# Sparse tiles routed first, with part of their row gathers beside the dense tiles' routing; gates of equal experts added by the DMA

## The chip, the cores and the metric

One core of a Trainium2 chip runs the whole program. The metric is the device time of one execution in microseconds, less is better. Engines are named as the profile names them: PE (TensorE), DVE (VectorE), ACT (ScalarE), POOL (GpSimd), SP (SyncE). SP and POOL issue the DMAs that matter here; POOL alone issues the indirect ones, whose row or element addresses come from an index tile.

## The reference, cut to what matters

The layer ends in a mixer of 128 x 128 = 16384 single-neuron experts (PEER). Each of 1056 tokens picks 16 experts in each of 8 heads:

```python
s1, s2 = scores of the two half queries against 128 keys each
v1, i1 = lax.top_k(s1, 16);  v2, i2 = lax.top_k(s2, 16)
cand = (v1[..., :, None] + v2[..., None, :]).reshape(L, 8, 256)
best, flat = lax.top_k(cand, 16)
expert = row * 128 + col                 # from i1, i2 and flat
gate = softmax(best)
act = gelu(einsum('lhkd,ld->lhk', u_tab[expert], xr))
out = einsum('lhk,lhkd->ld', gate * act, v_tab[expert])
```

One token can pick the same expert in several heads; its gates then add up. Everything before the mixer (norms, a Mamba-2 scan, stick-breaking attention) is not touched by the change and takes the first 1072 us.

## The kernel before

Tokens are 9 tiles of 128 (the last has 32). Two ways of computing the mixer run side by side:

- **Dense** for tiles 0 to 5 (768 tokens): PE computes the hidden values of all 16384 experts for all 768 tokens (128 steps of 128 experts, u times x, kept in `scratch_hidden`), and then multiplies gate times hidden by all rows of v. The gate matrix `scratch_gates` (16384 x 768) is zeroed first, and the 768 x 128 gates are put into it by 768 indirect DMAs ("scatters", L1585), each with 128 single elements: one slot of one tile.
- **Sparse** for tiles 6 to 8: the u and v rows of each picked expert are gathered by 288 indirect DMAs ("gathers", L1632, 128 rows of 8 KB, 1 MB each). DVE makes the dot product (`dot`, L1643), ACT the gelu and the gate (L1652, L1657), DVE adds coefficient times v row (`add`, L1666). Six buffers (`BUFS`) hold gathered rows; a gather waits until the row six units before it is added (`consumed`).

Four stages follow each other, each ended by a barrier of all engines:

1. `retrieval_phase` (1072 to 1330 us): scores and the top 16 of each half.
2. `routing_phase` (1330 to 2016 us): PE makes 80 of the dense hidden steps from weights split in advance. DVE routes the tiles in the order 0 to 8 (`tile`), and after the next tile `merge` runs for a dense one: 128 instructions (L1806) that replace each gate by the sum of all gates of the same expert of that token, so that scatters which hit the same element write the same value. POOL issues 350 scatters from step 17 on (`route_scatters`); each head of a tile waits for the head before it to land (`scattered`). At the end SP packs the routes of tile 8 (`routes_packed_at`).
3. `hidden_phase` (2016 to 2502 us): the last 46 hidden steps, with weights split by ACT and DVE (L1475), 104 units of the sparse way spread over the steps (`uses`), and 150 scatters.
4. `value_phase`: two passes of 128 steps (three dense tiles each) over the v rows; 268 scatters, spread over the first 122 steps, and 80 units lie beside the first pass (2502 to 3072 us), 104 units beside the second (3072 to 3720 us). SP loads the gates of the second pass only when all scatters of its tiles have landed (L1975).

Within a step POOL's order is: gathers of the step, then scatters of the step. DVE's order in stage 3 is: split of the next weights, `add` of the step before, `dot` of this step; ACT computes the sparse gelus of step j between the two halves of step j+1, so that PE, ACT, DVE and POOL are tied to each other through `landed`, `dotted`, `coef_ready` and `consumed`. How many gathers, units and scatters a stage has is set by hand in the constants at the top of the file.

Of the kernel before, what the change touches and what calls it, by code (L numbers as in the profile page):

```python
# [7 lines left out]

# [8 lines left out]
F32 = mybir.dt.float32  # L17
# [6 lines left out]
P = 128  # L24
# [44 lines left out]
ROUTE_ORDER = tuple(range(TILES))  # L69
# [3 lines left out]
BUFS = 6  # L73
# [3 lines left out]
SAME_ROWS = 8  # L77
EXP_AT = (3, 7, 18, 29, 40, 51, 62, 73, 77)
SCATTER_FROM, ROUTE_SCATTERS = 17, 350
HIDDEN_SCATTERS = 500  # L80
HIDDEN_UNITS, FIRST_PASS_UNITS = 104, 80
# [1175 lines left out]
def retrieval_phase(nc, t, x_hi, x_lo, w_q, keys, top_v, top_i, zeros, zeroed):  # L1257
# [4 lines left out]
    with phase(nc, "retrieve") as (sb, ps, sem, blk):  # L1262
        w_raw = sb("w_raw", [P, DC, P])
        w_hi, w_lo = sb("w_hi", [P, 2, DC, P], F32R), sb("w_lo", [P, 2, DC, P], F32R)
        key_tile = sb("key_tile", [P, 2, KEYS])
        query = sb("query", [P, 2, TOK])
        scores = sb("scores", [P, 2, TILES, KEYS])
        rest = sb("rest", [P, TILES, KEYS])
# [3 lines left out]
        early = Hidden(nc, t, sb, ps, sem, x_hi, x_lo, 0, EARLY_RETRIEVE, acc)  # L1272
# [7 lines left out]
        with blk as block:  # L1280
            @block.sync
            def _(sp):
                credit(sp, lo_ready, 1)

                def pair(i):
                    for u in range(2):
                        sp.wait_ge(lo_ready, 2 * i + u + 1)
                        sp.dma_start(w_raw[:], w_q[bass.ds(2 * i + u, 1)].rearrange("a p k m -> p (a k) m")).then_inc(w_landed, 16)
                        sp.wait_ge(scored, 6 * i + 3 * u + 3)
                        sp.dma_start(key_tile[:, u], keys[bass.ds(2 * i + u, 1)].rearrange("a p n -> (a p) n")).then_inc(k_landed[u], 16)  # L1290
# [24 lines left out]
            def _(act):  # L1315
# [3 lines left out]
                def split_high(i, u):  # L1319
                    act.wait_ge(w_landed, 32 * i + 16 * u + 16)  # L1320
                    act.wait_ge(projected, 6 * i + 3 * u + 3)
                    nc.scalar.activation(w_hi[:, u], w_raw[:], ACT.Copy).then_inc(hi_ready, 1)
# [71 lines left out]
            def _(dve):  # L1394
                dve.wait_ge(cleared, 2)

                def split_low(i, u):
                    dve.wait_ge(hi_ready, 2 * i + u + 1)
                    nc.vector.tensor_tensor(w_lo[:, u], w_raw[:], w_hi[:, u].bitcast(F32), ALU.subtract).then_inc(lo_ready, 1)
# [35 lines left out]
class Hidden:  # L1435


    def __init__(self, nc, t, sb, ps, sem, x_hi, x_lo, base, tiles, acc=None):
        self.nc, self.t, self.x_hi, self.x_lo, self.base, self.tiles = nc, t, x_hi, x_lo, base, tiles
        self.raw = sb("u_raw", [P, 2, DC, P])  # L1440
        self.hi, self.lo = sb("u_hi", [P, 2, DC, P], F32R), sb("u_lo", [P, 2, DC, P], F32R)
        self.out = sb("hidden_out", [P, 2, ND, NBD])
# [43 lines left out]
class ReadyHidden(Hidden):  # L1486
# [3 lines left out]
    def __init__(self, nc, t, sb, ps, sem, x_hi, x_lo, base, tiles):  # L1490
# [4 lines left out]
        self.acc = ps("hidden", [P, ND, 512])  # L1495
# [8 lines left out]

    def multiply(self, pe, j, n):
# [4 lines left out]
        project(self.nc, self.acc[:, n, :NBD], self.hi[:, j % 2], self.lo[:, j % 2], self.x_hi, self.x_lo, n, NBD).then_inc(self.products, 1)  # L1510
# [36 lines left out]
class Routes:  # L1547


    def __init__(self, nc, ctx, consts):  # L1550
# [7 lines left out]
        self.merged = sb("merged", [P, DENSE_TILES, HK])  # L1558
        self.packed_gate, self.packed_at = sb("packed_gate", [P, SAMPLE]), sb("packed_at", [P, SAMPLE], U32)
        self.routed = ctx.enter_context(nc.semaphore("routed"))  # L1560
        self.merged_ready = ctx.enter_context(nc.semaphore("merged_ready"))
# [4 lines left out]
class Scatter:  # L1566
# [11 lines left out]
    def issue(self, pool, count):  # L1578
        for i, h, k in self.units[self.done:self.done + count]:
            slot = h * TOPK + k  # L1580
            if k == 0:
                pool.wait_ge(self.routes.merged_ready, HK * (i + 1))
                if h:
# [3 lines left out]
                                    self.routes.merged[:, i, slot:slot + 1], None).then_inc(self.routes.scattered[i], 16)  # L1587
# [3 lines left out]
class Sparse:  # L1591
# [84 lines left out]
def routing_phase(nc, consts, t, x_hi, x_lo, top_v, top_i, routes, scatter, mixed, zeroed):  # L1676
# [3 lines left out]
    with phase(nc, "route") as (sb, ps, sem, blk):  # L1680
        wide_buf = sb("wide_buf", [P, 2, HK * TOPK])
        cand = wide_buf[:, 0].rearrange("p (h i j) -> p h i j", h=PEER_HEADS, i=TOPK)
        rest = wide_buf[:, 1].rearrange("p (h n) -> p h n", h=PEER_HEADS)
        found = wide_buf[:].rearrange("p s (a i) -> p s a i", i=TOPK)
        best_v, best_i = sb("best_v", [P, PEER_HEADS, TOPK]), sb("best_i", [P, PEER_HEADS, TOPK], U32)
        half_i, half = sb("half_i", [P, 2, PEER_HEADS, TOPK], U32), sb("half", [P, 2, HK])
        rows, expert = sb("rows", [P, 2, HK]), sb("expert", [P, DENSE_TILES, HK])
        same = mixed[:, 1, :SAME_ROWS * HK].rearrange("p (s k) -> p s k", s=SAME_ROWS)
# [5 lines left out]
        step, maxed, exp_done, ids_landed = sem("step"), sem("maxed"), sem("exp_done"), sem("ids_landed")  # L1694
        exps = [EXP_AT[i] for i in range(TILES)]
        route_scatters = [0] * SCATTER_FROM + spread_evenly(ROUTE_SCATTERS, EARLY_ROUTE - SCATTER_FROM)
        with blk as block:
            @block.sync
            def _(sp):
                sp.dma_start(routes.token_ids[:], t["token_ids"]).then_inc(ids_landed, 16)  # L1700
                early.load(sp, 0)
                early.load(sp, 1)
                for j in range(EARLY_ROUTE):
                    if j + 2 < EARLY_ROUTE:
                        early.load(sp, j + 2)
                    for n in range(ND):
                        early.store(sp, j, n)
                sp.wait_ge(routes.routed, TILES)
                for a in range(GROUPS):
                    rows_a, cols_a = slice(SAMPLE * a, SAMPLE * a + SAMPLE), slice(SAMPLE * a, SAMPLE * a + SAMPLE)  # L1710
                    sp.dma_start(routes.packed_gate[rows_a], routes.gate[:SAMPLE, TILES - 1, cols_a]).then_inc(routes.packed, 16)
                    sp.dma_start(routes.packed_at[rows_a], routes.at[:SAMPLE, TILES - 1, cols_a]).then_inc(routes.packed, 16)
# [3 lines left out]
            def _(act):  # L1716
                for j in range(EARLY_ROUTE):
                    for n in range(ND):
                        early.activate(act, j, n)
                    for i in range(TILES):  # L1720
                        if exps[i] == j:
# [11 lines left out]
            def _(pool):  # L1733
                pool.wait_ge(zeroed, 16 * ZERO_DMAS)
                for j in range(EARLY_ROUTE):
                    scatter.issue(pool, route_scatters[j])

            @block.vector
            def _(dve):
# [8 lines left out]
                def tile(i, at):  # L1748
                    n = tokens_of(at)
# [4 lines left out]
                                                 halves[:, :, 1].unsqueeze(2).to_broadcast(shape), ALU.add))  # L1754
                    sums = cand[:n].rearrange("p h i j -> p h (i j)")
                    for h in range(PEER_HEADS):
                        last = nc.vector.max(best_v[:n, h, :8], sums[:, h])
                    link(last)
                    for h in range(PEER_HEADS):
                        nc.vector.max_index(best_i[:n, h, :8], best_v[:n, h, :8], sums[:, h])  # L1760
                    for h in range(PEER_HEADS):
                        last = nc.vector.match_replace(rest[:n, h], best_v[:n, h, :8], sums[:, h], LOWEST)
                    link(last)
                    for h in range(PEER_HEADS):
                        last = nc.vector.max(best_v[:n, h, 8:], rest[:n, h])
                    link(last)
                    nc.vector.tensor_tensor(shifted[:n], best_v[:n], best_v[:n, :, :1].to_broadcast([n, PEER_HEADS, TOPK]),
                                            ALU.subtract).then_inc(maxed, 1)
                    for h in range(PEER_HEADS):
                        last = nc.vector.max_index(best_i[:n, h, 8:], best_v[:n, h, 8:], rest[:n, h])  # L1770
                    link(last)
                    nc.vector.tensor_scalar(half_i[:n, 0], best_i[:n], 4, None, ALU.logical_shift_right)
                    link(nc.vector.tensor_scalar(half_i[:n, 1], best_i[:n], TOPK - 1, None, ALU.bitwise_and))
                    link(nc.vector.tensor_copy(half[:n], half_i[:n].rearrange("p a h k -> p a (h k)")))
                    wide = [n, HK, TOPK]
                    for s in range(2):
                        last = nc.vector.tensor_tensor(found[:n, s], half[:n, s].unsqueeze(2).to_broadcast(wide),
                                                       iota[:n, :TOPK].unsqueeze(1).to_broadcast(wide), ALU.is_equal)
                    link(last)
                    for s in range(2):  # L1780
                        by_head = found[:n, s].rearrange("p (h k) i -> p h k i", h=PEER_HEADS)
                        last = nc.vector.tensor_tensor(by_head, by_head, places[:, :, s].unsqueeze(2).to_broadcast(shape), ALU.mult)
                    link(last)
                    link(nc.vector.tensor_reduce(rows[:n], found[:n], AX.X, ALU.add))
                    dve.wait_ge(exp_done, i + 1)
                    nc.vector.tensor_reduce(total[:n], shifted[:n], AX.X, ALU.add)
                    if at < DENSE_TILES:
                        link(nc.vector.scalar_tensor_tensor(expert[:n, at], rows[:n, 1], float(KEYS), rows[:n, 0], ALU.mult, ALU.add))
                    else:
                        link(nc.vector.scalar_tensor_tensor(routes.at[:n, at], rows[:n, 1], float(KEYS), rows[:n, 0], ALU.mult, ALU.add))  # L1790
                    link(nc.vector.reciprocal(total[:n], total[:n]))
                    if at < DENSE_TILES:
                        nc.vector.scalar_tensor_tensor(routes.at[:n, at], expert[:n, at], float(DENSE),
# [4 lines left out]
                    held(dve, routes.routed, i + 1, passed)  # L1798

                def merge(i):  # L1800

                    for slot in range(HK):
                        row = same[:, slot % SAME_ROWS]
                        if i or slot >= SAME_ROWS:
                            dve.wait_ge(routes.merged_ready, HK * i + slot - SAME_ROWS + 1)
                        nc.vector.scalar_tensor_tensor(row, expert[:, i], expert[:, i, slot:slot + 1], routes.gate[:, i],  # L1806
                                                       ALU.is_equal, ALU.mult,
                                                       accum_out=routes.merged[:, i, slot:slot + 1]).then_inc(routes.merged_ready, 1)

                dve.wait_ge(ids_landed, 16)  # L1810
                for i, at in enumerate(ROUTE_ORDER):
# [449 lines left out]
```

## Time and profile before

| | us |
|---|---|
| time before, median of 3 runs (3714.58 to 3726.5) | 3716.87 |
| profiled execution, span from first to last instruction | 3720.5 |
| stages before retrieval / retrieval | 1072 / 258 |
| routing (80 hidden steps) | 686 |
| hidden (46 steps) | 486 |
| value, first pass / second pass | 570 / 648.5 |

For the profiled execution the page gives the span alone, 3720.5 us, within the range of the three times. The page names PE as busy 90% of the span, DVE 68%, POOL 49%; matmuls are pipelined, so PE can be busy all the time and still run below its rate. The stages have different limits, so they are read one by one, from the tables by stretch. The granted clock of PE is 0.94 over the whole span.

### The profile page before, as it was taken

How to read it: one execution, taken by the hardware profiler on the slowest of the kernel's cores; microseconds unless marked ns; L12 is line 12 of the kernel's file. 1: busy time of each engine (PE TensorE's matmuls, PEld its weight loads, DVE VectorE, ACT ScalarE, POOL GpSimd, SP SyncE). 2: the span in 40 equal slices, each digit the busy share in tenths (PEclk: the TensorE clock that was granted, in tenths of full speed). 3: DMA queues.
4: the chain of work that ended last, by engine and by line, in shares of the span. 5: the costliest groups of instructions: out<-in, count | busy, mean ns of one | idle time of the engine just before them, and what ended most of it. 6: DMA issues, size and time to landing. Idle time of an engine off the chain costs nothing. (4 is left out here: it accounts for less than half of the span.)

```text
span 3720.5 us, 48818 instructions
## 1 busy us (share of the span) xinstructions
PE 3348.8 (90%) x16719; PEld 2852.6 (77%) x16719; DVE 2517.4 (68%) x6029; ACT 1100.5 (30%) x2170; POOL 1810.8 (49%) x1506
## 2 busy tenths in 40 slices
PE   4998778899989989999998999959999987989888
PEld 4998644444779989999998888857887765767776
DVE  4921765344338988777774677639887778989895
ACT  2322233334322211111112222214433334333333
POOL 4881077400041003777771688867888872333320
PEclk9999878798889999999999999989999998999999
DMA  4794079500349235555556899979999989999995
GB/s 174 295 350 189 15 241 315 205 1 1 119 184 406 78 125 172 172 172 172 172 172 204 318 359 341 351 273 372 365 351 355 350 312 355 398 392 400 390 371 177
DMA packets 291089, 945.44 MB, mean 254 GB/s; under 512 B 55456, under 2 KB 156960, under 8 KB 232000
## 3 DMA queue, kind: packets, MB, share of 16 engines
q1 hardware_dynamic: 186240, 457.68, 34.9%
q0 software_dynamic: 102912, 478.63, 34.5%
q10 hardware_dynamic: 1728, 6.49, 0.4%
q8 instruction: 113, 1.85, 0.2%
q14 instruction: 96, 0.79, 0.1%
HBM read 742.76 MB, written 199.45 MB: 253 GB/s over the span
## 5 line engine op out<-in xcount | busy, mean ns | idle before, releaser
L1585 POOL DMA_INDIRECT scratch_gates<-routes_merged,routes_at x768 | 935.0, 1217 | 591.8 <-DVE mixed L1806 321.8
L2034 PE MATMUL val_acc<-n_hi 128*128 128x512 f32 x1536 | 615.9, 401 | 136.5 <-DVE n_lo L2069 132.7
L2036 PE MATMUL val_acc<-n_hi,n_lo 128*128 128x512 f32 x1536 | 608.4, 396 | 0.0
L2035 PE MATMUL val_acc<-n_lo,n_hi 128*128 128x512 f32 x1536 | 608.4, 396 | 0.0
L1632 POOL DMA_INDIRECT sparse_rows<-in_uv_rows,routes_at x256 | 378.5, 1479 | 459.7 <-DVE mixed L1666 342.7
L1643 DVE CUSTOM_DVE_ANT_0 sparse_rows<-sparse_rows,mixed 128x1024 f32<-128x1024 f32 x288 | 351.6, 1223 | 199.6 <-DMA sparse_rows<-in_uv_rows,routes_at 165.3
L2034 PEld LDWEIGHTS val_acc<-n_hi 128*128 128x128 f32 x1536 | 294.5, 192 | 228.8 <-DVE n_lo L2058 149.0
L122 PE MATMUL route_hidden<-n_hi,route_u_both 128*128 128x384 f32 x1280 | 432.6, 338 | 11.4 <-DMA route_u_both<-scratch_u_split 11.4
L123 PE MATMUL route_hidden<-n_lo,route_u_both 128*128 128x384 f32 x1280 | 434.2, 339 | 0.0
L124 PE MATMUL route_hidden<-n_hi,route_u_both 128*128 128x384 f32 x1280 | 432.9, 338 | 0.0
L1666 DVE SCALAR_TENSOR_TENSOR mixed<-sparse_rows,sparse_coef,mixed 128x1024 f32<-128x1024 f32 x288 | 364.6, 1283 | 9.8 <-ACT sparse_coef L1657 9.6
L2036 PEld LDWEIGHTS val_acc<-n_hi,n_lo 128*128 128x128 f32 x1536 | 294.4, 192 | 63.6
L2035 PEld LDWEIGHTS val_acc<-n_lo,n_hi 128*128 128x128 f32 x1536 | 294.9, 192 | 60.0
L2058 DVE TENSOR_TENSOR n_lo<-val_v_raw,n_hi 128x1024 fp32r<-128x1024 f32 x256 | 313.0, 1223 | 31.8 <-ACT n_hi L2006 31.8
L2006 ACT ACTIVATE n_hi<-val_v_raw 128x1024 fp32r<-128x1024 f32 x256 | 268.7, 1050 | 206.6 <-PE val_acc L2036 143.5
L122 PE MATMUL hid_hidden<-n_hi,hid_u_hi 128*128 128x384 f32 x736 | 259.4, 352 | 54.7 <-DVE hid_u_lo L1475 54.5
L123 PE MATMUL hid_hidden<-n_lo,hid_u_hi 128*128 128x384 f32 x736 | 254.9, 346 | 0.0
L124 PE MATMUL hid_hidden<-n_hi,hid_u_lo 128*128 128x384 f32 x736 | 254.0, 345 | 0.0
L122 PEld LDWEIGHTS route_hidden<-n_hi,route_u_both 128*128 128x128 f32 x1280 | 241.2, 188 | 11.7 <-DMA route_u_both<-scratch_u_split 11.7
L1471 ACT ACTIVATE route_hidden_out<-route_hidden 128x384 f32<-128x384 f32 x160 | 78.7, 492 | 565.0 <-PE route_hidden L124 564.9
L124 PEld LDWEIGHTS route_hidden<-n_hi,route_u_both 128*128 128x128 f32 x1280 | 241.4, 189 | 0.0
L123 PEld LDWEIGHTS route_hidden<-n_lo,route_u_both 128*128 128x128 f32 x1280 | 241.2, 188 | 0.0
(293 smaller groups left out, 6305.7 us busy)
## 6 DMA issues: line engine op xcount, KB each, us to landing
val_v_raw<-in_v_rows SPq DMA_DIRECT2D x256, 512.0 KB, 7.2
route_u_both<-scratch_u_split SPq DMA_DIRECT2D x80, 1024.0 KB
scratch_gates<-mixed POOLq DMA_DIRECT2D x96, 512.0 KB, 51.6
val_gate<-scratch_gates SPq DMA_DIRECT2D x256, 192.0 KB, 7.9
val_coef<-scratch_hidden SPq DMA_DIRECT2D x256, 192.0 KB
scratch_u_split<-inproj_u_both POOLq DMA_DIRECT2D x40, 1024.0 KB, 5.1
scratch_u_split<-sb_u_both POOLq DMA_DIRECT2D x40, 1024.0 KB, 5.2
scratch_hidden<-route_hidden_out SPq DMA_DIRECT2D x160, 192.0 KB
```

The lines of the kernel that those rows point to most:

```text
L122: nc.tensor.matmul(out, w_hi[:, k, :], x_hi[:, k, tok], start=(k == 0), stop=False)
L123: nc.tensor.matmul(out, w_hi[:, k, :], x_lo[:, k, tok], start=False, stop=False)
L124: last = nc.tensor.matmul(out, w_lo[:, k, :], x_hi[:, k, tok], start=False, stop=(k == DC - 1))
L1585: pool.indirect_dma_start(self.t["gates"].rearrange("c r (l o) -> (c r l) o", o=1), bass.IndirectOffsetOnAxis(ap=self.routes.at[:, i, slot ...
L1632: pool.indirect_dma_start(self.rows[:, n % BUFS], None, self.t["uv_rows"], bass.IndirectOffsetOnAxis(ap=self.index(u, s), axis=0)).then_in ...
L1643: self.nc.vector.tensor_tensor_reduce(row, row, self.x[u], 1.0, 0.0, ALU.mult, ALU.add, self.hidden[:, u, s:s + 1]).then_inc(self.dotted, 1)
L1666: self.nc.vector.scalar_tensor_tensor(self.y[u], self.rows[:, n % BUFS, D:], self.coef[:, u, s:s + 1], self.y[u], ALU.mult, ALU.add).then_ ...
L2006: nc.scalar.activation(v_hi[:, s], v_raw[:, s], ACT.Copy).then_inc(v_split, 1)
L2034: nc.tensor.matmul(out, c_hi[:, s, tok], v_hi[:, s, to], start=(j == 0), stop=False)
L2035: nc.tensor.matmul(out, c_hi[:, s, tok], v_lo[:, s, to], start=False, stop=False)
L2036: last = nc.tensor.matmul(out, c_lo[:, s, tok], v_hi[:, s, to], start=False, stop=(j == KEYS - 1))
L2058: nc.vector.tensor_tensor(v_lo[:, s], v_raw[:, s], v_hi[:, s].bitcast(F32), ALU.subtract).then_inc(v_ready, 1)
```

## The change

The routing order becomes 6, 7, 8, 0 to 5. The sparse work starts inside the routing stage: tile 8's routes are packed at step 14, 5 gathers are issued, and from step 15 on 104 units are gathered, dotted and added there. For that the row buffers (now 5) live through retrieval and routing, where retrieval uses their space for its own tiles; DVE's routing of a tile becomes a generator of 15 pieces that are dealt out over the steps; and the hidden accumulator in PSUM gets a second buffer. `merge` and its tiles are gone: the scatter adds into memory (`compute_op=ALU.add`) the unmerged gate, and waits for `routed` in place of `merged_ready`. The shares of the stages become:

| | routing | hidden | first pass | second pass |
|---|---|---|---|---|
| scatters before / after | 350 / 290 | 150 / 210 | 268 / 268 | 0 / 0 |
| units before / after | 0 / 104 | 104 / 84 | 80 / 44 | 104 / 56 |
| gathers before / after | 0 / 109 | 110 / 84 | 80 / 44 | 98 / 51 |

```diff
-ROUTE_ORDER = tuple(range(TILES))
+ROUTE_ORDER = tuple(range(DENSE_TILES, TILES)) + tuple(range(DENSE_TILES))
-BUFS = 6
+BUFS = 5
-SCATTER_FROM, ROUTE_SCATTERS = 17, 350
+PIECES = 15
+SPARSE_FROM, ROUTE_UNITS = 15, 104
+SCATTER_FROM, ROUTE_SCATTERS = 24, 290
 HIDDEN_SCATTERS = 500
-HIDDEN_UNITS, FIRST_PASS_UNITS = 104, 80
+HIDDEN_UNITS, FIRST_PASS_UNITS = 84, 44
...
 class ReadyHidden(Hidden):
-        self.acc = ps("hidden", [P, ND, 512])
+        self.acc = ps("hidden", [P, 2, ND, 512])
...
     def multiply(self, pe, j, n):
-        if j >= 1:
-            pe.wait_ge(self.activated, ND * (j - 1) + n + 1)
+        if j >= 2:
+            pe.wait_ge(self.activated, ND * (j - 2) + n + 1)
...
 class Scatter:
             if k == 0:
-                pool.wait_ge(self.routes.merged_ready, HK * (i + 1))
+                pool.wait_ge(self.routes.routed, ROUTE_ORDER.index(i) + 1)
...
-                                    self.routes.merged[:, i, slot:slot + 1], None).then_inc(...)
+                                    self.routes.gate[:, i, slot:slot + 1], None,
+                                    compute_op=ALU.add).then_inc(...)
...
 class Sparse: def gather
-                pool.wait_ge(self.routes.routed, TILES)
+                pool.wait_ge(self.routes.routed, SPARSE_TILES)
...
 def routing_phase
+        uses = [0] * SPARSE_FROM + spread_evenly(ROUTE_UNITS, EARLY_ROUTE - SPARSE_FROM - 2) + [0, 0]
+        first = spread_evenly(PIECES * SPARSE_TILES, SPARSE_FROM - 1)
+        pieces = first + spread_evenly(PIECES * DENSE_TILES, EARLY_ROUTE - len(first) - 2) + [0, 0]
...
             def _(act):
-                    for n in range(ND):
-                        early.activate(act, j, n)
+                    early.activate(act, j, 0)
+                    if j >= 1:
+                        sparse.activate(act, uses[j - 1])
+                    early.activate(act, j, 1)
...
             def _(pool):
                 pool.wait_ge(zeroed, 16 * ZERO_DMAS)
+                sparse.gather(pool, BUFS)
                 for j in range(EARLY_ROUTE):
+                    sparse.gather(pool, uses[j])
                     scatter.issue(pool, route_scatters[j])
...
-                def merge(i):
-                    for slot in range(HK):
...
-                for i, at in enumerate(ROUTE_ORDER):
-                    tile(i, at)
-                    if 1 <= i <= DENSE_TILES:
-                        merge(i - 1)
+                work = itertools.chain.from_iterable(tile(i, at) for i, at in enumerate(ROUTE_ORDER))
+                for j in range(EARLY_ROUTE):
+                    if j >= 1:
+                        sparse.add(dve, uses[j - 1])
+                    for _ in range(pieces[j]):
+                        next(work)
+                    sparse.dot(dve, uses[j])
...
 def hidden_phase
             def _(pool):
-                sparse.gather(pool, BUFS)
                 for j in range(LATE):
```

## Rows read from the trace of the kernel before

**Rows 1.** Busy time by stage; columns: stretch, length, busy (count), clock, DMA.

```profile
core 0: us, PE busy (x) PEld busy (x) DVE busy (x) ACT busy (x) POOL busy (x), PEclk, DMA share, GB/s
1330.00:2016.00 686.00, 677.18 (x3840) 676.86 (x3840) 505.05 (x2244) 104.64 (x187) 383.85 (x350) 0.99 0.55 170
2016.00:2502.00 486.00, 409.80 (x2208) 403.48 (x2208) 304.63 (x360) 124.67 (x347) 363.07 (x262) 0.93 0.89 326
2502.00:3072.00 570.00, 530.33 (x2286) 434.89 (x2286) 452.83 (x618) 220.44 (x414) 443.84 (x345) 0.96 0.96 350
3072.00:3720.50 648.50, 564.02 (x2326) 442.40 (x2326) 540.67 (x743) 252.02 (x500) 166.55 (x101) 0.95 0.93 356
```

**Rows 2.** Timeline of POOL: start, length, line, tiles, [idle before, releaser].

```profile
1446.47 2.26 POOL L1585 DMA_INDIRECT scratch_gates<-routes_merged,routes_at  x1 [316.03 <-DVE mixed L1806]
...
2020.34 0.99 POOL L1632 DMA_INDIRECT sparse_rows<-in_uv_rows,routes_at  x1 [65.97 <-DMA routes_packed_at<-routes_at]
...
2043.42 1.74 POOL L1632 DMA_INDIRECT sparse_rows<-in_uv_rows,routes_at  x1 [15.29 <-DVE mixed L1666]
...
3071.61 0.97 POOL L1632 DMA_INDIRECT sparse_rows<-in_uv_rows,routes_at  x1 [0.30 <-issue]
```

**Rows 3.** DVE's split of v rows in two windows of the second pass.

```profile
L2058 DVE TENSOR_TENSOR n_lo<-val_v_raw,n_hi x64: 1216/1221/1230, 3292.4 to 3596.2; 128x1024 fp32r<-128x1024 f32 x64
...
L2058 DVE TENSOR_TENSOR n_lo<-val_v_raw,n_hi x22: 1218/1226/1237, 3608.0 to 3688.5; 128x1024 fp32r<-128x1024 f32 x22
```

**Rows 4.** The same split in the first pass, an early window.

```profile
L2058 DVE TENSOR_TENSOR n_lo<-val_v_raw,n_hi x41: 1211/1221/1252, 2539.6 to 2705.5; 128x1024 fp32r<-128x1024 f32 x41
```

**Rows 5.** Timeline of POOL and then of DVE, a stretch of the hidden stage.

```profile
2119.36 0.96 POOL L1585 DMA_INDIRECT scratch_gates<-routes_merged,routes_at  x1 [0.30 <-issue]
...
2122.05 2.02 POOL L1632 DMA_INDIRECT sparse_rows<-in_uv_rows,routes_at  x1 [0.30 <-issue]
...
2119.67 1.23 DVE L1643 CUSTOM_DVE_ANT_0 sparse_rows<-sparse_rows,mixed 128x1024 f32<-128x1024 f32 x1 [6.76 <-DMA sparse_rows<-in_uv_rows,routes_at]
...
2121.95 3.68 DVE L1666 SCALAR_TENSOR_TENSOR mixed<-sparse_rows,sparse_coef,mixed 128x1024 f32<-128x1024 f32 x3
```

**Rows 6.** The same two engines in a stretch of the routing stage.

```profile
1630.98 2.45 POOL L1585 DMA_INDIRECT scratch_gates<-routes_merged,routes_at  x1 [0.30 <-issue]
1633.73 0.97 POOL L1585 DMA_INDIRECT scratch_gates<-routes_merged,routes_at  x1 [0.30 <-issue]
...
1630.26 2.33 DVE L1753 TENSOR_TENSOR route_wide_buf<-top_v 128x2048 f32<-128x2048 f32 x1
1632.74 1.41 DVE L1757 MAX8 route_best_v<-route_wide_buf 128x8 f32<-128x256 f32 x4
```

**Rows 7.** Groups by line, hidden stage: busy, mean ns | idle before, releasers.

```profile
L1666 DVE SCALAR_TENSOR_TENSOR mixed<-sparse_rows,sparse_coef,mixed 128x1024 f32<-128x1024 f32 x104 | 128.6, 1283 | 9.8 <-ACT sparse_coef L1657 9.6
L1643 DVE CUSTOM_DVE_ANT_0 sparse_rows<-sparse_rows,mixed 128x1024 f32<-128x1024 f32 x104 | 126.5, 1222 | 128.9 <-DMA sparse_rows<-in_uv_rows,routes_at 107.3 <-DMA sparse_rows<-in_uv_rows,routes_packed_at 17.7 <-DMA mixed<-mixed 3.6
L1475 DVE TENSOR_TENSOR hid_u_lo<-hid_u_raw,hid_u_hi 128x1024 fp32r<-128x1024 f32 x46 | 56.3, 1224 | 6.8 <-ACT hid_u_hi L1465 6.8
```

**Rows 8.** Groups by line: DVE's operations of the routing stage; POOL's direct DMA.

```profile
L1806 DVE SCALAR_TENSOR_TENSOR mixed<-route_expert,routes_gate 128x128 f32<-128x128 f32 x768 | 210.5, 369 | 1.3 <-DVE routes_gate L1796 1.1
L1782 DVE TENSOR_TENSOR route_wide_buf<-route_wide_buf,top_i 128x2048 f32<-128x2048 f32 (+1 forms) x18 | 40.4, 2288 | 1.3
L1753 DVE TENSOR_TENSOR route_wide_buf<-top_v 128x2048 f32<-128x2048 f32 (+1 forms) x9 | 20.8, 2316 | 3.3 <-DMA routes_token_ids<-in_token_ids 3.0
L1310 POOL DMA_DIRECT2D scratch_gates<-mixed x96 | 50.2, 532 | 0.3 <-POOL mixed L1306 0.3
```

**Rows 9.** ACT's gelus of the routing stage, one line: count, first and last start.

```profile
L1471 ACT ACTIVATE route_hidden_out<-route_hidden x160: 491/492/497, 1342.5 to 2012.4; 128x384 f32<-128x384 f32 x160
```

**Rows 10.** Waits, longest first: scatters of POOL, then SP before the second pass.

```profile
POOL scratch_gates L1585 <- DMA scratch_gates<-routes_merged,routes_at: 23.3, 5, 9.5
...
SPq L1975 <- DMA scratch_gates<-routes_merged,routes_at: 31.6, 1, 31.6
```

More of the change, by code:

```diff
@@ L1254, in held, with retrieval_phase @@
     dve.sem_inc(passed, 1)
[L1257 removed]
+def retrieval_phase(nc, t, x_hi, x_lo, w_q, keys, top_v, top_i, zeros, zeroed, space):
     with phase(nc, "retrieve") as (sb, ps, sem, blk):
[L1263 removed]
+        sizes = (DC * P, 2 * TOK, 2 * TILES * KEYS, TILES * KEYS, 2 * DC * P, 2 * ND * NBD)
+        ends = list(itertools.accumulate(sizes))
+        w_flat, query_flat, scores_flat, rest_flat, raw_flat, out_flat = (
+            space[:, end - size:end] for size, end in zip(sizes, ends))
+        w_raw = w_flat.rearrange("p (k m) -> p k m", m=P)
+        query = query_flat.rearrange("p (u t) -> p u t", u=2)
+        scores = scores_flat.rearrange("p (u a n) -> p u a n", u=2, n=KEYS)
+        rest = rest_flat.rearrange("p (a n) -> p a n", n=KEYS)
         w_hi, w_lo = sb("w_hi", [P, 2, DC, P], F32R), sb("w_lo", [P, 2, DC, P], F32R)
         key_tile = sb("key_tile", [P, 2, KEYS])
[L1266 to L1268 removed]
         best_v, best_i = sb("best_v", [P, TILES, TOPK]), sb("best_i", [P, TILES, TOPK], U32)
@@ L1503, in load, with activate @@
         sp.dma_start(self.both[:, j % 2].bitcast(F32), self.t["u_split"][j]).then_inc(self.landed[j % 2], 16)
+    def activate(self, act, j, n):
+        if j >= 2:
+            act.wait_ge(self.stored[j % 2], 16 * ND * (j // 2))
+        act.wait_ge(self.products, ND * j + n + 1)
+        self.nc.scalar.activation(self.out[:, j % 2, n], self.acc[:, j % 2, n, :NBD], ACT.Gelu).then_inc(self.activated, 1)
     def multiply(self, pe, j, n):
@@ L1673, in spread_evenly, with routing_phase @@
     return [total * (i + 1) // steps - total * i // steps for i in range(steps)]
-def routing_phase(nc, consts, t, x_hi, x_lo, top_v, top_i, routes, scatter, mixed, zeroed):
+def routing_phase(nc, consts, t, x_hi, x_lo, top_v, top_i, routes, scatter, sparse, mixed, zeroed):
     with phase(nc, "route") as (sb, ps, sem, blk):
[L1681 to L1684, printed above, removed]
+        wide = [sb("wide_buf", [P, HK * TOPK])[:], mixed[:, :2].rearrange("p k t -> p (k t)")[:, :HK * TOPK]]
+        cand = wide[0].rearrange("p (h i j) -> p h i j", h=PEER_HEADS, i=TOPK)
+        rest = wide[1].rearrange("p (h n) -> p h n", h=PEER_HEADS)
+        found = [buf.rearrange("p (a i) -> p a i", i=TOPK) for buf in wide]
         best_v, best_i = sb("best_v", [P, PEER_HEADS, TOPK]), sb("best_i", [P, PEER_HEADS, TOPK], U32)
         half_i, half = sb("half_i", [P, 2, PEER_HEADS, TOPK], U32), sb("half", [P, 2, HK])
-        rows, expert = sb("rows", [P, 2, HK]), sb("expert", [P, DENSE_TILES, HK])
-        same = mixed[:, 1, :SAME_ROWS * HK].rearrange("p (s k) -> p s k", s=SAME_ROWS)
+        rows, expert = sb("rows", [P, 2, HK]), sb("expert", [P, HK])
         shifted = sb("shifted", [P, PEER_HEADS, TOPK])
@@ L1702, in _ @@
                 early.load(sp, 1)
+                for a in range(1, GROUPS):
+                    sp.dma_start(sparse.x[2][SAMPLE * a:SAMPLE * a + SAMPLE], sparse.x[2][:SAMPLE]).then_inc(sparse.packed, 16)
                 for j in range(EARLY_ROUTE):
@@ L1780, in tile @@
[L1780 to L1784, printed above, removed]
+                        link(nc.vector.tensor_tensor(found[s][:n], half[:n, s].unsqueeze(2).to_broadcast(wide_shape),
+                                                     iota[:n, :TOPK].unsqueeze(1).to_broadcast(wide_shape), ALU.is_equal))
@@ L1828, in _ @@
                 make.load(sp, 1)
-                for a in range(1, GROUPS):
-                    sp.dma_start(sparse.x[2][SAMPLE * a:SAMPLE * a + SAMPLE], sparse.x[2][:SAMPLE]).then_inc(sparse.packed, 16)
                 for j in range(LATE):
@@ L2153, in build @@
                 mix_phase(nc, consts, mixed, n_hi, n_lo, w2_row, t)
+            sparse = Sparse(nc, late, t, routes, mixed)
             with ExitStack() as tops:
```

90 lines of the change are left out of this document (47 added, 43 removed).

## The prediction

> **What bounds the kernel now.** Four views, in this order. The table by stage [rows 1] shows four stages with different limits. In routing PE is busy 677 of 686 us at clock 0.99 while POOL is busy 384: PE's own pace is the limit, and the last POOL instruction there ends at 1954 (2020.34 less 65.97 idle) [rows 2], 62 us before the stage. In the hidden stage and the first pass it is POOL that has no slack. Each of its indirect DMAs is followed by 0.30 us of issue [rows 2, 5], so 262 of them cost 363 + 79 = 442 of 486 us, and 345 cost 444 + 104 = 548 of 570 us [rows 1]. At the end of the first pass SP still waits 31.6 us for scatters [rows 10]. The second pass has few POOL instructions and DMA share 0.93. Its steps take (3596.2 - 3292.4) / 63 = 4.82 us while there are gathers, and (3688.5 - 3608.0) / 21 = 3.83 us in the last ones, which have none [rows 3]: there the gathers' megabytes are the limit, and 3.83 is PE's pace.
>
> So I count POOL's time, up to the end of the first pass, as one queue. It starts at 1446 and ends at 3072 [rows 2], with 768 scatters and 190 gathers.
>
> **What one POOL instruction costs.** Alone it is 0.97 + 0.30 = 1.27 us, for a scatter of 128 elements as for a gather of 1 MB [rows 2, 5]. Beside certain DVE work it is longer. In the routing stage a scatter that starts at 1630.98 lasts 2.45 us: DVE began an addition of two SBUF tiles at 1630.26 that lasts 2.33; the next scatter starts at 1633.73 under MAX8, with one wide input, and lasts 0.97 [rows 6]. In the hidden stage a gather at 2122.05, just after DVE began a chain of `add`, lasts 2.02; a scatter at 2119.36, before DVE began, lasts 0.96 [rows 5]. So a two-input DVE operation that is under way when POOL starts holds POOL until it ends. Means by stage, with the 0.30: routing 384 / 350 = 1.10, so 1.40; hidden 1.39, so 1.69; first pass 1.29, so 1.59 [rows 1].
>
> Here the Trainium skill bears. Its page "SBUF — State Buffer", section "Who interferes with whom", says that a DVE instruction with two SBUF inputs contends with a GpSimd instruction that reads SBUF, and the rows agree. The same section adds, as an inference, that such an operation does not stall descriptor generation, which only writes; by that every indirect DMA here would stay at its price alone. The rows of 2.45 and 2.02 us speak against it; I keep it as the rule of rival B.
>
> In the hidden stage the two-input operations fill (128.6 + 126.5 + 56.3) / 486 = 0.64 of the time [rows 7] and add 1.39 - 0.97 = 0.42 us to an instruction: 0.66 us per unit of share. I scale by that.
>
> **The change, part by part.**
>
> *Merge away, units in.* Routing loses 210.5 us of L1806, whose instructions are 0.37 us short [rows 8], and gets 104 units of 1.28 + 1.22 us [rows 7], 261 us. DVE's total hardly moves, but it holds POOL longer at a time. With the wide operations of the tiles (two of L1782, two of L1777 taken as equal to them, one L1753 [rows 8]: 4 x 2.29 + 2.32 = 11.5 us a tile) the share in a stretch of 600 us is (89 units x 2.51 + 5.2 tiles x 11.5) / 600 = 0.47. That adds 0.31: 1.58 us per POOL instruction, between the floor 1.27 and the hidden stage's 1.69, and nearest to the latter's kind of work.
>
> *Start of the scatters.* A PE step is (2012.4 - 1342.5) / 159 x 2 = 8.43 us [rows 9]. Routing three tiles takes DVE 3 x (505 - 210.5) / 9 = 98 us [rows 1, 8], so the sparse routes are ready for SP's packing after step 14. On POOL, the gathers of step j stand ahead of the scatters of step j, and with 5 buffers the last of them waits until all units of step j are added; those are activated between the halves of step j+1. The first scatter (step 24) therefore waits for PE's step 25: 1336 + 25.5 x 8.43 = 1551, and 3 us of gelu and `add`: 1554, against 1446 now. In the 80 us before, POOL issues some 20 gathers and is otherwise idle.
>
> *Routing stage.* From 1554 POOL has 290 scatters and 90 gathers: 380 x 1.58 = 600, plus 10 us of head-to-head waits (23.3 us in five waits now [rows 10]), ends at 2164. In a step that is 5.2 + 1.65 instructions, 10.8 us, against PE's 8.43. POOL's lag uses up the 5 buffers, then `dot` waits for `landed`, ACT for `dotted`, PE for ACT, behind the second accumulator buffer. Cost: 2164 - 2016 = **+148**. Ends: at 1.27, 2047 (+31); at 1.69, 2206 (+190). PE alone would end at 2016; the idle that hid POOL's work is used up.
>
> *Hidden stage.* The wait for packing moves away, but POOL waits for the first `add` again (15.3 us now [rows 2]; 20 taken, since it starts with full buffers). Then 84 gathers and 210 scatters. DVE's share is (84 x 2.51 + 56) / 490 = 0.54, so 0.97 + 0.36 + 0.30 = 1.63: 20 + 294 x 1.63 = 499, **+13**. Ends: PE's floor 46 x 8.43 + 14 of start = 402 (-84), and 20 + 294 x 1.69 = 517 (+31).
>
> *First pass.* 312 POOL instructions in place of 348: 312 x 1.59 = 496. PE's steps were (2705.5 - 2539.6) / 40 = 4.15 us early in the pass [rows 4], with 0.63 gathers a step; with 0.34 I take 3.95, between that and 3.83. 128 x 3.95 + 14 = 520 is the larger, and SP's 31.6 us wait goes: **-50** (ends 505 and 545: -65, -25).
>
> *Second pass.* 51 gathers in place of 98: the 104 steps that have them go from 4.82 to 3.95, **-90** (ends: 3.83, -103; 4.15, -70). The last steps and the tail stay.
>
> *Accumulate.* No scatter of the trace adds. The nearest rows say that POOL's price does not depend on what the DMA does (a gather and a scatter alone, both 0.97), so I take +0. Something that POOL writes less would be a gain, but the floor of 0.96 is the same for all its indirect DMAs, so none is taken. At most I take that it writes a second list, the price of a whole direct DMA: 0.53 us [rows 8]. In the memory the DMA reads before it writes; that lengthens the head-to-head waits, 10 us already taken.
>
> *At nothing:* the packing DMAs and stores on SP (PE is two weight tiles ahead), the sparse gelus on ACT (busy 105 of 686), the space shared with retrieval.
>
> **Sum.** 148 + 13 - 50 - 90 = +21: 3720.5 + 21 = 3741.5. The profiled span lies 3.6 above the median, so the forecast is **3738**. The price of 674 POOL instructions in the two middle stages is known to 0.08 us, 54 us: own range 3685 to 3790.
>
> **Rivals.**
>
> *A, the forecast (0.50).* POOL becomes the limit of routing, and gives back what the second pass wins.
>
> *B, faster (0.28).* POOL is held no longer than by the merges now: 1.40 [rows 1]. Routing ends at 1554 + 532 + 10 = 2096 (+80), hidden 20 + 294 x 1.40 = 432 (-54): 80 - 54 - 50 - 90 = -114, **3603**. At 1.27 it is 31 - 84 - 50 - 90 = -193, 3524, which is what the skill's inference gives. It decides from 1.55 us per instruction down, where 674 x 0.03 eats the +21. For it: the 1.40 already contains tile operations of 2.3 us, and a stage that POOL stretches thins out the DVE work. Against: a hold of 2.02 us at the first `add` of a chain [rows 5], and the hidden stage's 1.69.
>
> *C, slower by the accumulate (0.17).* Half of the upper bound, 0.27: routing +78, hidden +57, first pass (496 + 72 = 568 against 520) +48: **3921**. The full 0.53 gives +154, +111 and +118: 4121. The skill's page "Collectives: The Full Stack" (Stop ④) draws an add in the DMA as two reads and one write, where a copy has one of each; by half as many descriptors again, that would be this case; no row here shows it.
>
> *D (0.05).* The change does not do what it says in the second pass: its steps stay at 4.82, limited by something other than gathers. +90: 3828.
>
> **How the numbers follow.** About 0.3% (11 us) is what a measurement of this kernel can tell from no change. B and 0.15 of A (below 3706) are faster: 0.28 + 0.07 = 0.35. Same, 3706 to 3728, is 0.2 of A: 0.10, with the edges of B 0.11. The rest is slower: 0.54. Range: from 3590, which leaves out the lower two fifths of B (0.11), to 3930, which leaves out nearly half of C (0.08). Both signs hold much, so A's own range stands beside it: 3685 to 3790.
>
> **What would show it.** Right: routing stage some 830 us long with POOL at 1.55 to 1.6 us from start to start, PE idle there on ACT, its clock below 0.99; first scatter near 1554; steps of the second pass under 4.1 us. B: routing under 780 us. C: a scatter alone above 1.1 us in place of 0.97. D: second-pass steps above 4.6. Wrong altogether: POOL idle between scatters after step 35, which would mean that another engine or the landing of gathers sets routing's pace; or u weights that land late, since the stage's 170 GB/s at share 0.55 [rows 1] get 109 MB more.

## The result, and the profile after

| | us |
|---|---|
| before, median of 4 runs beside it (3714.58 to 3726.5) | 3717.86 |
| after, median of 4 runs (4120.15 to 4127.94) | 4123.78 |
| ratio after / before, 95% interval | 1.1084 [1.1061, 1.1107] |
| forecast | 3738, range 3590 to 3930 |

The change makes the kernel slower by 406 us, far outside the range. The page of after has a span of 4126.2 us. Its table by stage, with the columns and the four stretches of [rows 1] (routing, hidden, first pass up to the last scatter, second pass):

```profile
1336.40:2320.80 984.40, 741.42 (x3840) 716.37 (x3840) 553.60 (x1031) 135.11 (x396) 641.04 (x399) 0.90 0.75 235
2320.80:2920.90 600.10, 434.44 (x2208) 423.46 (x2208) 254.62 (x298) 115.55 (x307) 463.21 (x294) 0.86 0.75 218
2920.90:3570.00 649.10, 543.86 (x2286) 442.61 (x2286) 370.97 (x510) 203.71 (x342) 534.70 (x310) 0.92 0.86 251
3570.00:4126.20 556.20, 531.94 (x2326) 436.98 (x2326) 431.12 (x599) 231.40 (x404) 86.55 (x53) 0.98 0.89 324
```

Against [rows 1] that is +298 us in routing, +114 in hidden, +79 in the first pass and -92 in the second (and routing begins 6 us later). The losses lie where POOL has scatters; the second pass, which has none, wins what was forecast. The granted clock of PE fell to 0.90 and 0.86 in the first two stages (0.99 and 0.93 before), means between its full 2.4 GHz and 1.2; PE is idle 243 and 166 us in them, 9 and 76 before.

The same two lines of POOL, first all scatters and gathers (shortest, median and longest in ns, first and last start), then a stretch of POOL's timeline at the end of routing, when PE, ACT and DVE have finished the stage:

```profile
L1595 POOL DMA_INDIRECT scratch_gates<-routes_gate,routes_at x768: 1548/1596/3736, 1570.2 to 3567.1; - x192
...
L1643 POOL DMA_INDIRECT sparse_rows<-in_uv_rows,routes_at x256: 944/1021/2991, 1477.4 to 3980.9; - x128
```

```profile
2263.95 1.55 POOL L1595 DMA_INDIRECT scratch_gates<-routes_gate,routes_at  x1 [0.30 <-issue]
2265.81 1.55 POOL L1595 DMA_INDIRECT scratch_gates<-routes_gate,routes_at  x1 [0.30 <-issue]
2267.67 1.55 POOL L1595 DMA_INDIRECT scratch_gates<-routes_gate,routes_at  x1 [0.30 <-issue]
2269.53 1.01 POOL L1643 DMA_INDIRECT sparse_rows<-in_uv_rows,routes_at  x1 [0.30 <-issue]
2270.85 0.97 POOL L1643 DMA_INDIRECT sparse_rows<-in_uv_rows,routes_at  x1 [0.30 <-issue]
```

A scatter that adds takes POOL at least 1.55 us, a gather still 0.94 to 1.02. The prediction had named this as the sign of rival C: "a scatter alone above 1.1 us in place of 0.97".

POOL is alone there until the barrier. From the first scatter to the barrier, 750 us, it has no idle time but 0.30 us of issue before each instruction and 18.8 us of waits for scatters to land: it is the bound. ACT's next instruction, in the hidden stage, comes after 64.82 us of idling, and PE's first matmul after 81.68:

```profile
2320.78 1.28 ACT L1887 ACT_TABLE_LOAD   x1 [64.82 <-PEq L109]
...
2329.09 0.69 PE L123 MATMUL hid_hidden<-n_hi,hid_u_hi 128*128 128x384 f32 x1 [81.68 <-DVE hid_u_lo L1481]
```

Inside routing PE is held up too. These are the waits between the first scatter and the barrier (engine and line, what for: us in total, times, longest): PE waits for ACT's gelus, ACT for the sparse dots, the dots for gathered rows, as forecast; it also waits for weights, which the sum of the forecast had at nothing.

```profile
ACT sparse_coef L1663 <- DVE sparse_hidden L1654: 551.8, 82, 15.5
DVE sparse_rows L1654 <- DMA sparse_rows<-in_uv_rows,routes_at: 239.1, 66, 10.4
...
PE route_hidden L123 <- ACT route_hidden_out L1515: 94.4, 35, 8.1
...
PE route_hidden L123 <- DMA route_u_both<-scratch_u_split: 64.7, 34, 5.6
```

### The profile page after: what moved, and what is told of

The parts are those of the page before. It is cut to its first block and busy times, and to the rows that moved or that the text cites. A ratio compares the mean times of both kernels' runs of the same rounds, so it can differ in the third digit from the quotient of the medians.

```text
span 4126.2 us, 47316 instructions
## 1 busy us (share of the span) xinstructions
PE 3426.9 (83%) x16719; PEld 2918.6 (71%) x16719; DVE 2330.0 (56%) x4502; ACT 1085.0 (26%) x2170; POOL 2179.7 (53%) x1506
## 3 DMA queue, kind: packets, MB, share of 16 engines
q0 software_dynamic: 188928, 478.63, 37.6%
## 5 line engine op out<-in xcount | busy, mean ns | idle before, releaser
L1595 POOL DMA_INDIRECT scratch_gates<-routes_gate,routes_at x768 | 1343.0, 1749 | 273.9 <-issue 232.0
L1643 POOL DMA_INDIRECT sparse_rows<-in_uv_rows,routes_at x256 | 341.4, 1334 | 808.3 <-DVE mixed L1677 412.3
L123 PE MATMUL route_hidden<-n_hi,route_u_both 128*128 128x384 f32 x1280 | 461.1, 360 | 176.0 <-ACT route_hidden_out L1515 94.4
L124 PE MATMUL route_hidden<-n_lo,route_u_both 128*128 128x384 f32 x1280 | 452.4, 353 | 0.0
L125 PE MATMUL route_hidden<-n_hi,route_u_both 128*128 128x384 f32 x1280 | 450.1, 352 | 0.0
L123 PE MATMUL hid_hidden<-n_hi,hid_u_hi 128*128 128x384 f32 x736 | 270.5, 367 | 200.9 <-DVE hid_u_lo L1481 200.8
L2027 ACT ACTIVATE n_hi<-val_v_raw 128x1024 fp32r<-128x1024 f32 x256 | 270.1, 1055 | 493.3 <-PE val_acc L2057 383.5
L123 PEld LDWEIGHTS route_hidden<-n_hi,route_u_both 128*128 128x128 f32 x1280 | 256.0, 200 | 201.0 <-ACT route_hidden_out L1515 104.0
L1663 ACT ACTIVATE sparse_coef<-sparse_hidden 128x1 f32<-128x1 f32 x288 | 56.2, 198 | 1018.4 <-DVE sparse_hidden L1654 1018.4
L123 PEld LDWEIGHTS hid_hidden<-n_hi,hid_u_hi 128*128 128x128 f32 x736 | 151.5, 206 | 211.8 <-DVE hid_u_lo L1481 211.8
L125 PE MATMUL hid_hidden<-n_hi,hid_u_lo 128*128 128x384 f32 x736 | 262.3, 356 | 0.0
L124 PEld LDWEIGHTS route_hidden<-n_lo,route_u_both 128*128 128x128 f32 x1280 | 256.4, 200 | 0.0
```

What stands on the lines that cost most here:

```text
L123: nc.tensor.matmul(out, w_hi[:, k, :], x_hi[:, k, tok], start=(k == 0), stop=False)
L124: nc.tensor.matmul(out, w_hi[:, k, :], x_lo[:, k, tok], start=False, stop=False)
L125: last = nc.tensor.matmul(out, w_lo[:, k, :], x_hi[:, k, tok], start=False, stop=(k == DC - 1))
L1595: pool.indirect_dma_start(self.t["gates"].rearrange("c r (l o) -> (c r l) o", o=1), bass.IndirectOffsetOnAxis(ap=self.routes.at[:, i, slot ...
L1643: pool.indirect_dma_start(self.rows[:, n % BUFS], None, self.t["uv_rows"], bass.IndirectOffsetOnAxis(ap=self.index(u, s), axis=0)).then_in ...
L2027: nc.scalar.activation(v_hi[:, s], v_raw[:, s], ACT.Copy).then_inc(v_split, 1)
```

## The experiments

Two theories stood against each other. **P**: POOL pays more for each scatter that adds, and POOL is the bound up to the end of the first pass. **U**: the units in the routing stage and the new order cost the time, with the add itself harmless. Under both lies **H**: two-input operations of DVE hold POOL's indirect DMAs. Of the add's price, **P1** says that it goes by the row, **P2** by the instruction.

**The change without the add.** It leaves out the summing of gates of equal experts.

```diff
-                                    self.routes.gate[:, i, slot:slot + 1], None,
-                                    compute_op=ALU.add).then_inc(...)
+                                    self.routes.gate[:, i, slot:slot + 1], None).then_inc(...)
```

> The changed kernel with one thing undone: the scatter writes its gate plainly, it does not add (so the summing of gates of equal experts of a token is left out). Theory P (POOL needs 0.58 us longer to issue an adding scatter: 1.55 alone against 0.97): routing loses 290 x 0.58 = 170 us, hidden 210 x 0.58 = 122, the first pass falls to PE's 520 from 649, total 4124 - 421 = 3703, range 3660 to 3750; a scatter alone 0.97. Rival U (the units beside the routing set the pace, by holding POOL and by their DMA traffic, and the adding is cheap): above 3950.

Measured: 3783.88 us (3777.16 to 3789.57), ratio 1.0153 [1.0122, 1.0185]. Its scatters and its table by stage:

```profile
L1595 POOL DMA_INDIRECT scratch_gates<-routes_gate,routes_at x768: 965/989/3092, 1579.3 to 3218.1; - x192
```

```profile
1344.20:2191.60 847.40, 708.18 (x3840) 693.73 (x3840) 551.97 (x1031) 134.84 (x395) 493.34 (x399) 0.94 0.77 273
2191.60:2704.20 512.60, 416.31 (x2208) 409.52 (x2208) 255.70 (x298) 116.72 (x307) 369.47 (x294) 0.91 0.74 255
2704.20:3219.30 515.10, 499.55 (x2194) 413.41 (x2195) 370.15 (x502) 200.88 (x334) 357.08 (x309) 0.98 0.94 317
3219.30:3785.20 565.90, 550.98 (x2420) 453.08 (x2418) 437.82 (x608) 236.40 (x412) 87.53 (x54) 0.99 0.87 319
```

So 340 of the 406 us are the add (346 by the two ratios): 984 - 847 = 137 in routing, 600 - 513 = 87 in hidden, 649 - 515 = 134 in the first pass, and -10 in the second, with -8 ahead of routing. The two passes need care: the cut is the last scatter, and here it comes before PE has done the pass (2194 matmuls, 2286 in after and before). Cut where PE has done as many (3240 us), the first pass takes 536 us and the second 545, and the add costs 113 us in the first and 11 in the second. U falls as the main cause; what it has is the remaining 60 to 66 us. The run is 34 us above the expected range: the add explains the loss, but the rest of the change is no gain.

**The add alone.** This is the kernel before, with its order and counts; it has no merge, and its scatters add.

```diff
-                pool.wait_ge(self.routes.merged_ready, HK * (i + 1))
+                pool.wait_ge(self.routes.routed, ROUTE_ORDER.index(i) + 1)
...
-                                    self.routes.merged[:, i, slot:slot + 1], None).then_inc(...)
+                                    self.routes.gate[:, i, slot:slot + 1], None,
+                                    compute_op=ALU.add).then_inc(...)
...
-                    if 1 <= i <= DENSE_TILES:
-                        merge(i - 1)
```

> The kernel before with the other half alone: no merge, scatters of plain gates that add; order of tiles, units and counts as before. Theory P: routing 350 x 1.9 from about 1375, ends near 2045 (+30); hidden 150 x 0.58 more, +61 to +87; first pass 268 x 0.58 more, +140 to +155; second pass as before: 3950, range 3900 to 4000. Rival U: 3700 to 3760, since no unit lies beside the routing.

Measured: 3985.32 us (3971.08 to 3988.93), ratio 1.0685 [1.0649, 1.072]. Its scatters have a shortest time of 1547 ns. Routing and the first pass of its table by stage:

```profile
1334.20:2073.60 739.40, 676.97 (x3840) 676.65 (x3840) 295.36 (x708) 104.61 (x187) 569.90 (x350) 0.96 0.67 157
...
2619.40:3338.60 719.20, 566.36 (x2286) 455.19 (x2286) 452.09 (x618) 218.83 (x414) 593.43 (x344) 0.89 0.92 278
```

POOL is busy 593.4 us in the first pass, and 344 times 0.30 us of issue make 103: 697 of 719 us. Before it was 548 of 570 [rows 1]. Both differences are 149 us: the stage grew by exactly POOL's growth. In routing, whose scatters had slack before, the stage grew by only 53 us though POOL's busy time grew by 186. P holds in the kernel before as well, with no unit moved.

**Four forms of the scatter.** The heads of a tile take turns: 128 rows adding (L1599), 128 rows plain (L1601), 64 rows adding (L1603), 64 rows plain (L1605). It leaves out half the tokens of two heads in four, and the summing in the plain ones.

```diff
+            n = (P, P, P // 2, P // 2)[h % 4]
...
+            if h % 4 == 0:
+                one = pool.indirect_dma_start(to, at, value, None, compute_op=ALU.add)
+            elif h % 4 == 1:
+                one = pool.indirect_dma_start(to, at, value, None)
...
```

> The changed kernel with four forms of scatter, by head: 128 rows adding, 128 rows plain, 64 rows adding, 64 rows plain, each on its own line (half the gates of two of four heads, and some sums, are left out). Theory P1 (the price of adding is written row by row): shortest adding 128 rows 1.55, plain 0.97, 64 rows adding less plain about 0.29. Rival P2 (a price per instruction): 64 rows adding less plain 0.58, as with 128 rows.

Measured in one run of 3899.31 us, of which only the durations and packets are used (shortest, median, longest in ns of each form):

```profile
L1599 POOL DMA_INDIRECT scratch_gates<-routes_gate,routes_at x192: 1547/1628/3284, 1573.1 to 3065.0; - x192
...
L1601 POOL DMA_INDIRECT scratch_gates<-routes_gate,routes_at x192: 954/990/3102, 1624.4 to 3150.4; - x192
...
L1603 POOL DMA_INDIRECT scratch_gates<-routes_gate,routes_at x192: 1404/1449/3069, 1663.5 to 3262.5; - x192
...
L1605 POOL DMA_INDIRECT scratch_gates<-routes_gate,routes_at x192: 892/912/3054, 1706.5 to 3335.6; - x192
```

The add costs 593 ns with 128 rows and 512 with 64 (shortest times; 638 and 537 by the medians). Half the rows save 14% of the price, not half: P2, a price per instruction, with little per row. The rows of a plain scatter cost 62 ns for 64.

The packets of the software queue (packets, MB, share of the DMA engines) go another way. The lines are: before in routing, where 350 scatters are all that it has; before in the second pass, with the 101 gathers of [rows 1] and the one that starts just ahead of it [rows 2]; then the whole of before, of after and of this run:

```profile
q0 software_dynamic: 11200, 0.20, 1.2%
...
q0 software_dynamic: 14688, 106.96, 41.4%
...
q0 software_dynamic: 102912, 478.63, 34.5%
...
q0 software_dynamic: 188928, 478.63, 37.6%
...
q0 software_dynamic: 133632, 478.53, 36.0%
```

A plain scatter has 11200 / 350 = 32 packets, a gather 14688 / 102 = 144. After has 86016 more than before, 112 for each of 768 scatters: one that adds has 144, that is 128 + 16. The run with four forms has (133632 - 102912) / 192 = 160 more than plain scatters for one of each form; 112 of them belong to the adding one of 128 rows and 48 are left. If a plain scatter of 64 rows has 32 as well, an adding one has 80, that is 64 + 16. So the packets of an add go by the row, while POOL's time hardly does; and a gather with 144 packets takes POOL 0.97 us, an adding scatter with 144 takes 1.55. The number of packets is not what sets POOL's time.

**Narrow operations in the units of routing.** This is the run without the add in which the dots and adds of the 104 units in the routing stage work on 32 of 1024 columns. It leaves out the rest of those units' sums, and the summing of equal experts.

```diff
-                        sparse.add(dve, uses[j - 1])
+                        sparse.add(dve, uses[j - 1], 32)
...
-                    sparse.dot(dve, uses[j])
+                    sparse.dot(dve, uses[j], 32)
```

> As the run with plain scatters, and in the routing stage alone dot and add work on 32 of 1024 columns (the rest of these 104 units' sums is left out); gathers are whole. Theory H (a two-input DVE operation under way holds POOL until it ends): a scatter's mean in the routing stage falls to about 1.05 us, from 1.15 to 1.30, and the stage gets 40 to 90 us shorter than with plain scatters. Rival (descriptor writing is not held by DVE): mean and stage stay within 10 us.

Measured: 3717.83 us (3703.14 to 3721.76), ratio to before 0.9984 [0.9963, 1.0006]. Routing takes 791.8 us against 847.4 without this edit (-56); the other stages are within 7 us. Its row of routing:

```profile
1337.00:2128.80 791.80, 696.40 (x3840) 685.75 (x3840) 338.19 (x1031) 135.71 (x396) 432.72 (x399) 0.95 0.82 292
```

In the routing stage, by line (busy us, mean ns), first with the wide operations, then with the narrow ones:

```profile
L1595 POOL DMA_INDIRECT scratch_gates<-routes_gate,routes_at x290 | 349.9, 1206 | 113.4 <-issue 87.5 <-DMA scratch_gates<-routes_gate,routes_at 25.9
```

```profile
L1595 POOL DMA_INDIRECT scratch_gates<-routes_gate,routes_at x290 | 309.8, 1068 | 114.8 <-issue 87.5 <-DMA scratch_gates<-routes_gate,routes_at 27.3
```

Gathers there went from 1298 to 1127 ns. POOL's busy time fell by 493.3 - 432.7 = 61 us and the stage by 56: H holds, and routing is POOL-bound also without the add: from its first scatter to the barrier POOL waits, besides issue, 26 us for landings with the wide operations and 27 with the narrow ones. A shorter dot also passes its result on earlier, which this run doesn't separate; that POOL's own instructions became shorter doesn't hang on that. The Trainium skill's page "SBUF — State Buffer", section "Who interferes with whom", infers for `tensor_tensor`, an operation with two inputs like these, that descriptor generation isn't held. The 138 ns per scatter speak against carrying that inference over to indirect DMAs.

**Two versions of the kernel before that use POOL's early idle time.** If POOL is the bound, the time that it idles ahead of the first scatter and the 62 us at the end of routing [rows 2] are what is to be had. Both keep order, merges and plain scatters.

```diff
-SCATTER_FROM, ROUTE_SCATTERS = 17, 350
-HIDDEN_SCATTERS = 500
+SCATTER_FROM, ROUTE_SCATTERS = 4, 450
+HIDDEN_SCATTERS = 566
...
-                    if 1 <= i <= DENSE_TILES:
-                        merge(i - 1)
+                    if i < DENSE_TILES:
+                        merge(i)
```

> The kernel before, order and merges kept, plain scatters; the merge of a dense tile now follows its own routing at once, in place of after the next tile's, and scatters start at step 4 in place of 17: 450 in routing, 116 in hidden, 202 in the first pass (350, 150, 268 before). If POOL's time up to the end of the first pass is what counts (my theory): the 316 us that POOL now idles ahead of its first scatter and the 62 us at routing's end take 100 scatters, which are 34 x 1.69 = 57 us less in hidden and 66 x 1.59 = 105 us less in the first pass, the latter down to PE's own pace: routing 686 (+-15), hidden 430, first pass 535, second 648; in all 3600 to 3670, first scatter near 1410. If POOL's queue were not what limits those two stages, but the adds and PE: 3700 to 3725. If the scatters' time beside the wide tile operations rises above 1.6 us, routing gets longer and eats it: 3700 to 3780.

The second version, against the first:

```diff
-SCATTER_FROM, ROUTE_SCATTERS = 4, 450
-HIDDEN_SCATTERS = 566
+SCATTER_FROM, ROUTE_SCATTERS = 4, 410
+HIDDEN_SCATTERS = 520
```

> As the run with early merges, but 410 scatters in routing, 110 in hidden, 248 in the first pass. By my theory routing ends with POOL idle again (686), hidden 425, the first pass with 328 POOL instructions x 1.59 = 522 still under PE's pace, some 540: 3600 to 3670, within 20 us of the other split. If 450 overfill routing, this one is the faster of the two by up to 40 us.

Measured: with 450 in routing 3672.98 us, ratio 0.987 [0.9836, 0.9905], just above its range; with 410 3648.54 us, ratio 0.9797 [0.9765, 0.9829]. The second is faster than both kernels. Its stages:

```profile
1340.80:2046.40 705.60, 679.12 (x3840) 678.51 (x3840) 504.71 (x2244) 104.41 (x187) 455.12 (x410) 0.98 0.54 165
2046.40:2456.80 410.40, 390.25 (x2208) 389.93 (x2208) 304.56 (x360) 123.84 (x347) 308.05 (x220) 0.97 0.98 386
2456.80:3002.00 545.20, 521.04 (x2286) 430.63 (x2286) 453.11 (x618) 220.93 (x414) 423.92 (x324) 0.98 0.99 367
3002.00:3648.70 646.70, 564.56 (x2326) 440.19 (x2326) 540.47 (x743) 252.09 (x500) 165.97 (x102) 0.95 0.93 357
```

Hidden falls from 486 to 410 us, near the 402 that the prediction gave as PE's floor, with the clock at 0.97; the first pass falls by 25 us, now at DMA share 0.99. Routing got 20 us longer than the 686 expected. 14 of them are one wait of PE for ACT, which itself waits 18.3 us for DVE: the merge now stands before the second tile's routing, and the step at which ACT makes that tile's exponential (`EXP_AT`) was left as it was. With 450 scatters routing is 748 us, since 40 more at 1.40 us end later. The expectation had another thing wrong: most of the idle time ahead of the first scatter lies in the retrieval stage, where no route exists yet. Within routing the wait was 1446 - 1330 = 116 us, and the earlier merge made it 1422 - 1341 = 81. The larger part of the 85 us that 60 more scatters take (at 1.41) came from the idle end of routing, of which 15 us are left.

## Why the prediction was wrong

**The step that failed is "Accumulate".** It said "The nearest rows say that POOL's price does not depend on what the DMA does (a gather and a scatter alone, both 0.97), so I take +0". Two kinds of DMA that copy say nothing of one that adds. The add costs 1.55 - 0.97 = 0.58 us, more than the 0.53 that was given as the most. With 768 scatters on the engine that I had called the bound, this was the largest term of the sum, and it was set at zero on an argument by likeness. The run without the add shows what stood in its place: 340 us. The full-price case of rival C stood in the text with 4121 us, against 4123.78 measured, but the range was cut at 3930 for its low chance. Its terms were +154, +111 and +118, 383 in sum; the runs give 137, 87 and 113, with 11 in the second pass and -8 ahead of routing, 340 in sum. POOL's busy time grew by 148 us in routing and 94 in hidden, 0.51 and 0.45 us per scatter, less than the shortest time did (a longer scatter may cover part of the hold by DVE; not tried). C's reason for the price, a second list that POOL writes, isn't shown by any run. That the total fits so well is in part luck: the rest of the sum was too low by 44 us.

**The rest of the sum** can be read from the run without the add (span 3785.2 against 3741.5 forecast):

| step | forecast | run without the add |
|---|---|---|
| routing begins | 1330 | 1344 |
| first scatter | 1554 | 1579 |
| us per POOL instruction in routing | 1.58 | 493.3 / 399 + 0.30 = 1.54 |
| routing | 834 | 847 |
| hidden, us per instruction / stage | 1.63 / 499 | 1.56 / 513 |
| first pass, cut after as many matmuls as before | 520 | 536 |
| second pass, the same | 558.5 | 545 |

- *Routing:* right in kind and size. POOL is the bound (the run with narrow operations shows it), and DVE's units hold it as costed. The +148 was +161. The first scatter came 25 us late, 14 of them because routing itself began later; why retrieval and what lies ahead of it grew by that (6 us in after) was not tried. Rival B's 1.40 is what the narrow operations give: 432.7 / 399 + 0.30 = 1.38.
- *Hidden stage:* the price per instruction was 0.07 too high, the stage 14 us longer than forecast; 294 x 1.56 = 459 leave 54 us for the head of the stage and the ties between the engines, where I had put 20. What of it is which was not separated.
- *First pass:* 16 us longer than forecast; why was not tried. *Second pass:* -103 here and -92 in after, forecast -90. DVE's split of v rows in after gives the step: (4059.3 - 3619.2) / 109 = 4.04 us, forecast 3.95, before 4.82 [rows 3]. The 104 steps with gathers give 81 of the 92 us; where the rest lies was not followed up.

```profile
L2079 DVE TENSOR_TENSOR n_lo<-val_v_raw,n_hi x110: 1212/1222/1228, 3619.2 to 4059.3; 128x1024 fp32r<-128x1024 f32 x110
```

- *At nothing:* PE waits for its weights in routing (64.7 us in 34 waits in after), which I had named as a sign of something "wrong altogether". From the first scatter on, the mean DMA share is 0.79 to 0.81; in the 98 us before, at 0.95, PE waits only 5.4 us for weights. So as far as means show, it isn't a full DMA that holds them. SP issues the load of a later step behind the store of this one, which waits for ACT's gelu; that the delay of ACT passes on this way is argued from the code, and wasn't tried. In the run with narrow operations PE waits only 3 us for ACT's gelus and still 52 us for weights, 11 of them at the start of the stage, so the cause stays open.
- *The wait at the start of the sparse work:* in after POOL gathers from 1477, when the packing of tile 8 has landed, 141 us into the stage, and its first scatter is 234 us into it (116 before). Dense tiles are now routed last, so the queue that sets the end starts later; the early merge shows that the other direction pays.

## What to carry to other kernels

Ask of each form of an instruction that no row shows how often it runs and on which engine: 768 times on the bound engine, 0.1 us of doubt is 77 us, and a range that doesn't hold its upper bound is too narrow. Work that seems free on another path (a merge of 210 us on DVE, which had slack) is not saved by moving it into the DMAs of the engine that has none. And before work is rearranged, look for idle time of the bound engine that an earlier start or another share fills: three counts and the place of one call gave 2%.

## What the runs showed of the hardware

- An indirect DMA of 128 single elements holds POOL 0.97 us when it copies and 1.55 when it adds into memory; with 64 elements 0.89 and 1.40. The price is mostly per instruction: about 0.43 us for the add itself and 1.3 ns per row, an estimate from the two points (512 and 593 ns).
- In the software queue a plain scatter of 128 elements counts 32 packets, an adding one 144, and a gather of 128 rows 144; POOL takes 0.97, 1.55 and 0.97 us for them. The Trainium skill's page "Collectives: The Full Stack", "Stop ④", draws an add in the DMA, for collectives, as two reads and one write. No count here shows the second read: a scatter's packets grew 4.5 times, while the megabytes that the profile counts stayed at 478.63.
- The waits of one head's scatters for those before it to land did not grow: 35.2 us in six waits with the add, 47.9 in six in the same kernel without it. What the add costs this kernel is time of the issuing engine; of a longer way through memory these waits show nothing.
